# Sparse attention by pairs of heads, with four-deep score, weight and transpose buffers

### Which function is being tuned?

```python
s_c = jnp.einsum('bgrqd,bgnd->bgrqn', qc, k_cmp) * scale
p_c = masked_softmax(s_c, cmp_end[None, :] <= t[:, None])
o_c = jnp.einsum('bgrqn,bgnd->bgrqd', p_c, v_cmp)
...
s_s = jnp.einsum('bgrqd,bgqkd->bgrqk', qc, k_s) * scale
p_s = masked_softmax(s_s, tok <= t[:, None])
o_s = jnp.einsum('bgrqk,bgqkd->bgrqd', p_s, v_s)
...
s_w = jnp.einsum('bgrqd,bgkd->bgrqk', qc, kw) * scale
p_w = masked_softmax(s_w, mask_w)
o_w = jnp.einsum('bgrqk,bgkd->bgrqd', p_w, vw)
...
return g[0] * o_c + g[1] * o_s + g[2] * o_w
```

### What was edited?

The units are taken in the order j, b, h, so that units 2p and 2p+1 are the two heads of one tile and branch. Scores and values are issued by pair: each of the two matmul shapes for the one head and then for the other, before the next shape. The buffers `nS`, `nP` and `nPT` are four deep, `nS` and `nPT` at other addresses, and scores use four PSUM banks. Scores run two pairs ahead of the transposes; the values of a pair are issued ahead of the next scores. The compressed weights are made before the loop, and their transposes go with those of units 0 to 7 into the same bank.

```diff
-        nS, nP, nPT = (_sm[:, 768 * n:768 * n + 768].rearrange("p (b n) -> p b n", b=2) for n in range(3))
+        nP = _sm[:, 0:1536].rearrange("p (b n) -> p b n", b=4)
+        nS = y[:].rearrange("p k t -> p (k t)")[:, 0:1536].rearrange("p (b n) -> p b n", b=4)
+        nPT = scr[:, 2560:4096].rearrange("p (b n) -> p b n", b=4)
...
-        UNITS = [(j, h, b) for j in range(KD) for h in range(2) for b in range(2)]
+        UNITS = [(j, h, b) for j in range(KD) for b in range(2) for h in range(2)]
+        PAIRS = len(UNITS) // 2
...
+            def scores(p):
+                for n in (2 * p, 2 * p + 1):
+                    if n >= 4:
+                        pe.wait_ge(n_min, n - 3)
+                    elif n == 3:
+                        pe.wait_ge(n_csub, 2)
                 for qt in range(2):
+                    for n in (2 * p, 2 * p + 1):
+                        j, h, b = UNITS[n]
+                        ins = nc.tensor.matmul(score_bank(n)[:, P * qt:P * qt + P * (qt + 1)], nq[DH * h:DH * h + DH, j, P * qt:P * qt + P],
+                                               nk[DH * h:DH * h + DH, 2 + 2 * b + j // 4, 0:P * (qt + 1)], start=True, stop=True)
+                        if qt:
+                            ins.then_inc(n_s, 1)
...
             def turned(n):
                 pe.wait_ge(n_p, n + 1)
...
+                if 2 <= n < 10:
+                    pe.wait_ge(n_cpt, n - 1)
                 dst = (acc[3], stat)[n % 2]
                 for at_, src in ((0, 0), (P, P), (2 * P, 2 * P)):
-                    ins = nc.tensor.transpose(dst[:, at_:at_ + P], nP[:, n % 2, src:src + P], ident[:])
+                    ins = nc.tensor.transpose(dst[:, at_:at_ + P], nP[:, n % 4, src:src + P], ident[:])
+                if n < 8:
+                    h, t, qt = n // 4, n // 2 % 2, n % 2
+                    pe.wait_ge(n_cp, h + 1)
+                    ins = nc.tensor.transpose(dst[:, 3 * P:4 * P], npc[:, h, 2 * qt + t, :], ident[:])
                 ins.then_inc(n_pt, 1)
...
+            def values(p):
+                for n in (2 * p, 2 * p + 1):
+                    j, h, b = UNITS[n]
+                    if b == 0 and j >= 2:
+                        pe.wait_ge(m_lo, 8 + j - 1)
+                        nc.tensor.matmul(mix[j % 2][DH * h:DH * h + DH, 0:SEQ], nvc[:, 2 * (j // 4) + h, j % 4, :], npct[:, h, j // 4, :],
+                                         start=True, stop=False)
+                for part in range(2):
+                    for n in (2 * p, 2 * p + 1):
+                        j, h, b = UNITS[n]
+                        g = 2 * (j // 4) + h
+                        dst = mix[j % 2][DH * h:DH * h + DH]
+                        if part == 0:
+                            pe.wait_ge(n_ptc, n + 1)
+                            nc.tensor.matmul(dst[:, 0:SEQ], nvt[:, b, DH * g:DH * g + DH], nPT[:, n % 4, 0:SEQ], start=(b == 0 and j < 2), stop=False)
+                        else:
+                            nc.tensor.matmul(dst[:, P:SEQ], nvt[:, b, 256 + DH * g:256 + DH * g + DH], nPT[:, n % 4, SEQ:SEQ + P],
+                                             start=False, stop=(b == 1 and j >= 2)).then_inc(n_o, 1)
...
+            for p in range(PAIRS + 1):
+                if p:
+                    values(p - 1)
+                if p == 4:
+                    pe.wait_ge(n_cpt, 8)
                     for j in range(2):
                         for h in range(2):
                             ins = nc.tensor.matmul(mix[j][DH * h:DH * h + DH, 0:SEQ], nvc[:, h, j, :], npct[:, h, 0, :], start=False, stop=True)
                         ins.then_inc(n_oc, 1)
+                if p + 2 < PAIRS:
+                    scores(p + 2)
+                if p < PAIRS:
+                    turned(2 * p)
+                    turned(2 * p + 1)
...
+            exps(0)
+            exps(1)
+            for p in range(PAIRS):
+                for n in (2 * p + 2, 2 * p + 3):
+                    if n < len(UNITS):
+                        exps(n)
+                for n in (2 * p, 2 * p + 1):
+                    act.wait_ge(n_pt, n + 1)
+                    if n >= 4:
+                        act.wait_ge(n_o, n - 3)
+                    src = (acc[3], stat)[n % 2]
+                    nc.scalar.activation(nPT[:, n % 4, :], src[:, 0:384], ACT.Copy).then_inc(n_ptc, 1)
+                    if n < 8:
+                        nc.scalar.activation(npct[:, n // 4, n // 2 % 2, P * (n % 2):P * (n % 2) + P], src[:, 3 * P:4 * P], ACT.Copy).then_inc(n_cpt, 1)
...
+        def score_bank(n):
+            return (acc[1], acc[2], mix[2], acc[0])[n % 4]
...
+            least(0)
+            least(1)
+            compressed(0)
+            compressed(1)
+            for p in range(PAIRS):
...
+                for n in (2 * p + 2, 2 * p + 3):
+                    if n < len(UNITS):
+                        least(n)
+                normal(2 * p)
+                normal(2 * p + 1)
```

More of the change, by code:

```diff
@@ L486, in build @@
             sem("n_" + s) for s in ("mask", "tr", "vt", "gt", "hid", "pos", "gelu", "comp", "kc", "vc"))
-        n_cs, n_cexp, n_csub, n_cp, n_ct, n_cpt = (sem("n_" + s) for s in ("cs", "cexp", "csub", "cp", "ct", "cpt"))
+        n_cs, n_cexp, n_csub, n_cp, n_cpt = (sem("n_" + s) for s in ("cs", "cexp", "csub", "cp", "cpt"))
         n_s, n_min, n_exp, n_p, n_pt, n_ptc, n_o = (sem("n_" + s) for s in ("s", "min", "exp", "p", "pt", "ptc", "o"))
@@ L643, in nsa_pe @@
             ins.then_inc(n_cs, 1)
[L645 to L650, removed]
-                for qt in range(2):
-                    ins = nc.tensor.matmul(acc[(n + 1) % 3][:, P * qt:P * qt + P * (qt + 1)], nq[DH * h:DH * h + DH, j, P * qt:P * qt + P],
-                                           nk[DH * h:DH * h + DH, 2 + 2 * b + j // 4, 0:P * (qt + 1)], start=True, stop=True)
-                ins.then_inc(n_s, 1)
+            def scores(p):
[4 more added lines that the diff above has]
+                        pe.wait_ge(n_csub, 2)
+                for qt in range(2):
+                    for n in (2 * p, 2 * p + 1):
[4 more added lines that the diff above has]
+                            ins.then_inc(n_s, 1)
             def turned(n):
@@ L661, in turned @@
                     pe.wait_ge(n_vt, 2)
+                if 2 <= n < 10:
+                    pe.wait_ge(n_cpt, n - 1)
                 dst = (acc[3], stat)[n % 2]
                 for at_, src in ((0, 0), (P, P), (2 * P, 2 * P)):
-                    ins = nc.tensor.transpose(dst[:, at_:at_ + P], nP[:, n % 2, src:src + P], ident[:])
-                ins.then_inc(n_pt, 1)
[L667 to L688, removed]
+                    ins = nc.tensor.transpose(dst[:, at_:at_ + P], nP[:, n % 4, src:src + P], ident[:])
[3 more added lines that the diff above has]
+                    ins = nc.tensor.transpose(dst[:, 3 * P:4 * P], npc[:, h, 2 * qt + t, :], ident[:])
@@ L764, in exps @@
                 act.wait_ge(n_min, n + 1)
-                if n >= 2:
-                    act.wait_ge(n_pt, n - 1)
+                if n >= 4:
+                    act.wait_ge(n_pt, n - 3)
                 for qt in range(2):
                     s = slice(P * qt, P * qt + P * (qt + 1))
-                    act.wait_ge(n_p, n - 1) if n >= 2 else None
-                    nc.scalar.activation(nP[:, n % 2, s], nS[:, n % 2, s], ACT.Exp, scale=-1.0, bias=nstat[:, 2 * (n % 2) + qt:2 * (n % 2) + qt + 1],
-                                         accum_out=nstat[:, 8 + 2 * (n % 2) + qt:9 + 2 * (n % 2) + qt]).then_inc(n_exp, 1)
+                    at_ = 2 * (n % 4) + qt
+                    nc.scalar.activation(nP[:, n % 4, s], nS[:, n % 4, s], ACT.Exp, scale=-1.0, bias=nstat[:, at_:at_ + 1],
+                                         accum_out=nstat[:, 48 + at_:49 + at_]).then_inc(n_exp, 1)
@@ L785, in nsa_act @@
                     attn_hi(act, 0, n_oc, 1)
                     attn_hi(act, 1, n_oc, 2)
-                elif n % 4 == 0 and n > 8:
-                    attn_hi(act, n // 4 - 1, n_o, n)
+                elif p % 2 == 0 and p > 4:
+                    attn_hi(act, p // 2 - 1, n_o, 2 * p)
             attn_hi(act, KD - 1, n_o, len(UNITS))
@@ L901, in least, with normal @@
                 dve.wait_ge(n_s, n + 1)
-                dve.wait_ge(n_mask, 4)
-                if n >= 2:
-                    dve.wait_ge(n_exp, 2 * n - 2)
+                if n >= 4:
+                    dve.wait_ge(n_exp, 2 * n - 6)
                 for qt in range(2):
                     s = slice(P * qt, P * qt + P * (qt + 1))
-                    ins = nc.vector.tensor_tensor_reduce(nS[:, n % 2, s], acc[(n + 1) % 3][:, s], nmask[:, s], 1.0, 3e38, ALU.add,
-                                                         ALU.min, nstat[:, 2 * (n % 2) + qt:2 * (n % 2) + qt + 1])
+                    ins = nc.vector.tensor_tensor_reduce(nS[:, n % 4, s], score_bank(n)[:, s], nmask[:, s], 1.0, 3e38, ALU.add,
```

(22 more changed lines are left out.)

### What did one profiled run look like?

One profiled execution on the slowest core, in us unless ns is written; L12 is line 12 of the kernel. 1 busy time (PEld: TensorE's weight loads), 2 busy tenths in 40 slices (PEclk: granted clock), 3 DMA queues, 4 the chain that ended last, 5 costly groups with the idle time before them and its releaser, 6 DMA issues.

```text
span 1936.8 us, 33026 instructions
## 1 busy us (share of the span) xinstructions
PE 1869.9 (97%) x13492; PEld 1728.8 (89%) x13492; DVE 1247.2 (64%) x2120; ACT 918.1 (47%) x1581; POOL 115.0 (6%) x150
## 2 busy tenths in 40 slices
PE   6989998999999999999999999999999999999997
PEld 5979997887569998999998879999999997589997
DVE  6867668764458666766555327765576658657664
ACT  7545444442455445544445325444554544445452
POOL 1001004200001000100000011000100010000000
PEclk9999999996599999999998989999999999889999
DMA  4214555540005556555533204555355561025553
GB/s 151 77 44 169 185 187 201 185 142 34 1 1 185 185 185 204 179 175 174 192 135 121 78 31 164 174 175 185 132 197 186 191 205 61 33 88 195 185 195 122
DMA packets 76038, 276.35 MB, mean 143 GB/s; under 512 B 8496, under 2 KB 9520, under 8 KB 75760
## 3 DMA queue, kind: packets, MB, share of 16 engines
q1 hardware_dynamic: 75168, 270.57, 40.8%
q0 software_dynamic: 288, 2.30, 0.4%
q10 hardware_dynamic: 432, 1.38, 0.2%
HBM read 273.16 MB, written 1.05 MB: 142 GB/s over the span
## 4 chain that ended last, share of the span: by engine, by line
PE 90%; DVE 6%; ACT 3%; DMA 1%; issue 1%; DVEq 0%; SPq 0%; ACTq 0%
PE acc L1562 42%; PE mix L1562 18%; PE acc L1558 5%; PE mix L265 3%; PE acc L1559 2%; PE acc L1582 2%; PE acc L652 2%; DVE wl L1806 1%; DMA arrived<-in_w 1%; PE mix L676 1%; PE acc L1067 1%; PE stat L1613 1%; PE acc L1636 1%; DVE xl L1818 1%; PE mix L1636 1%
## 5 line engine op out<-in xcount | busy, mean ns | idle before, releaser
L1806 DVE TENSOR_TENSOR wl<-arrived,wh 128x1024 fp32r<-128x1024 f32 x514 | 638.8, 1244 | 400.5 <-ACT wh L1682 389.0
L1682 ACT ACTIVATE wh<-arrived 128x1024 fp32r<-128x1024 f32 x514 | 541.7, 1057 | 588.9 <-DMA arrived<-in_w 587.9
L1562 PE MATMUL acc<-xh,wh 128*128 128x256 f32 (+1 forms) x1512 | 432.5, 286 | 0.0
L1562 PE MATMUL acc<-xh,wl 128*128 128x256 f32 (+1 forms) x1512 | 430.3, 285 | 0.0
L1562 PE MATMUL acc<-xl,wh 128*128 128x256 f32 (+1 forms) x1512 | 429.9, 284 | 0.0
L1562 PE MATMUL acc<-hx,wh 128*128 128x256 f32 (+1 forms) x1664 | 304.4, 284 | 0.0
L1562 PEld LDWEIGHTS acc<-xh,wh 128*128 128x128 f32 x1512 | 286.8, 190 | 5.1 <-issue 4.5
L1562 PEld LDWEIGHTS acc<-xh,wl 128*128 128x128 f32 x1512 | 287.0, 190 | 0.0
L1562 PEld LDWEIGHTS acc<-xl,wh 128*128 128x128 f32 x1512 | 285.9, 189 | 0.2
L1562 PE MATMUL mix<-xh,wh 128*128 128x256 f32 (+1 forms) x968 | 278.7, 288 | 1.5 <-DVE wl L1806 0.9
L1562 PE MATMUL mix<-xh,wl 128*128 128x256 f32 (+1 forms) x968 | 276.9, 286 | 0.0
(11 more groups left out here) (402 smaller groups left out, 2376.3 us busy)
## 6 DMA issues: line engine op xcount, KB each, us to landing
arrived<-in_w SPq DMA_DIRECT2D x514, 512.0 KB, 3.4
scr<-in_cmp_w POOLq DMA_DIRECT2D x1, 2048.0 KB, 9.0
x<-in_x ACTq DMA_DIRECT2D x2, 544.0 KB, 8.6
out<-x SPq DMA_DIRECT2D x8, 128.0 KB, 1.8
par<-in_par ACTq DMA_DIRECT2D x1, 259.0 KB, 4.4
scr<-in_positions POOLq DMA_DIRECT2D x1, 128.0 KB, 7.4
scr<-in_cmp_w POOLq DMA_DIRECT2D x1, 32.0 KB, 9.3
scr<-in_w_gate POOLq DMA_DIRECT2D x1, 32.0 KB, 2.5
```

Of the source, the lines that this page charges most:

```text
L1562: ins = nc.tensor.matmul(bank(name, t)[:, 0:L - c], w_part[:, h.slot, w], v_part[:, k, c:], start=(k == 0 and w_part is wh and v_part is h ...
L1682: nc.scalar.activation(wh[:, h.slot, :], raw(h.slot), ACT.Copy).then_inc(w_hi, 1)
L1806: nc.vector.tensor_tensor(wl[:, h.slot, :], raw(h.slot), wh[:, h.slot, :].bitcast(F32), ALU.subtract).then_inc(w_lo, 1)
```

### How fast was the old version?

| | |
|---|---|
| median of 3 runs | 1940.9 us (1938.9 to 1944.88) |
| profiled execution | 1938.55 us, span 1936.8 us |
| PE busy | 1869.9 us (97%) |
| DVE busy | 1247.2 us (64%) |
| ACT busy | 918.1 us (47%) |
| TensorE clock in 40 slices | 9999999996599999999998989999999999889999 |

### Faster or slower?

The kernel now needs 1.3% less time.

The changed kernel takes 1916.93 us (median of four runs, 1908.52 to 1917.86), the kernel before 1942.39 us beside it: a ratio of 0.9866, with an interval of 0.9838 to 0.9894. That is 25.5 us less, where 17 were forecast.

What follows compares the result with a forecast made beforehand. TensorE was taken to bound the pair stage and what follows; 10 us gained at full clock and 9 us at the lower clock, about 2 us lost at the start, sum 17 us less: 1924 us, range 1911 to 1943.

Steps and rivals of the forecast that it cites:

- the term for the lower clock: Pair stage of the sparse attention, clock at 0.50: about 2.3 us gained a pair, times four pairs 9 us.
- The size of the overlap: Pair stage at full clock: a third off scores, values and compressed value, 1.3 us a pair.
- The new wait: Between a pair's transposes and its values: ScalarE's copy of 0.49 us lies between, costing about 0.5 us a pair.
- The third: Saving read from the kernel before where heads alternate: 0.38 us an instruction against 0.56 on one half, same clock.
- The later start: Start of the pair stage: loses about 2 us, because VectorE makes both heads' compressed weights before the first unit.
- Nothing behind the stage takes it back: Behind the pair stage: the 17 us gain is kept in full, since TensorE bounds that part too.
- The way to end slower: Pair stage: interrupted matmul stretches keep the clock at 0.50, sixteen pairs 101 against 94 us, time about 1952 us; slower 0.15.

### Why was the prediction right in direction and too small in size?

The prediction said: TensorE bounds the pairs (a pair is the two heads of one tile and branch, a unit one of them), the heads overlap on the two halves of its array, and the time goes from 1941 to 1924 us. Measured were 25.5 us less, 1916.9 against 1942.4 us.

**The main cause is TensorE's clock.** In the kernel before it stayed at the lower level (0.50, 1.2 of 2.4 GHz) up to about 526 us, though TensorE had been busy without a break since 488 us; in the changed kernel it is up at 491.8 us. With the clock alone brought up early in the kernel before, by seven matmuls of which nobody reads the result, the time between the first and the last transposes falls from 88.7 to 69.5 us, 19.2 of the 30.7 us that the whole change takes off there. The early clock does not come from the overlap: with both units of a pair on the same half of TensorE's array it was up at about 489 us too. It came in all six kernels with the order by pairs, the four-deep buffers and the compressed weights ahead of the loop, one trace of each. Which of these brings it up was not isolated.

**The overlap is second.** The two heads of a tile use the two halves of the array. With the two units of a pair on the same half, and all else as changed, scores take 1.50 us a pair instead of 0.86, two pairs 8.77 instead of 7.70 us, and the stage 8.5 us more. The time is 1922.8 us, a ratio of 0.9926 (0.9898 to 0.9954) against 0.9866 (0.9838 to 0.9894); two kernels that kept the overlap and changed only the order of issue had 0.9889 and 0.9885 (0.9854 to 0.9919 together), so the time alone hardly tells them apart, and the trace does. The remaining 3 us of the 30.7 (69.5 to 66.5) go to the order by pairs and the deeper buffers together. The three shares are differences between neighbouring kernels, so each holds in that order of taking them.

**In the time of the whole kernel the clock is about half.** An estimate: the length of an execution times its mean granted clock is what it would last at full clock, if waits are counted like work. In 13 runs of the kernel before it is 1844 to 1849 us, though their times go from 1932.5 to 1945.7 us, so most of that spread is the clock's. In the four runs of the changed kernel it is 1832 to 1836 us. So about 12 us of the gain are less work and waiting, and the rest is the mean clock, 0.953 before and 0.959 after. With the overlap taken away it is 1842.5 us on average, 8.7 us more, near the 8.5 us of the stage. The higher clock is not the luck of one run: ten runs of the kernel before with the added matmuls, and ten with both units of a pair on one half, had 0.959 on average too. But the kernel before comes to it at times by itself: two of 19 further runs had 0.961 and 0.962 and took 1925 us, and no trace shows where they gained it.

**The step that failed** is the term for the lower clock. It was taken that four pairs would still run at 0.50, and be 9 us cheaper by overlap; in fact about one did, and in the stage the early clock was worth about twice that by itself.

**The size of the overlap** was taken as a third of scores and values, 1.3 us a pair, and half a microsecond was taken off for a new wait for ScalarE's copy. Scores lost one half (1.70 to 0.86). Values with the compressed value, the wait for the copy included, lost more than a quarter (2.03 to 1.47 us, the mean of two neighbouring pairs). That is 1.40 us a pair, of which waits for VectorE took back 0.57. Net 0.8 us a pair was forecast at full clock and 0.83 came (4.68 to 3.85): the right sum, but by luck, as it is made up otherwise. Two readings behind it were off. The third comes from merged lines whose length includes the run-out of the last instruction; by their starts it is 0.37 against 0.46 us, a fifth. And at the lower clock twice 1.3 us less the wait is 2.1 us a pair, not 2.3.

**The new wait** for ScalarE's copy between transposes and values is there: up to 0.5 us, 3.4 us in 11 times between 500 and 540 us. A larger one was not forecast: VectorE stands still for 10.9 us in five times in the same 40 us. ScalarE and VectorE each make one part of the attention output for the product behind the stage; VectorE's part comes ahead of the next row minima in its order, and waits for ScalarE's. With that part put behind the row minima two pairs took 6.57 instead of 7.70 us. So the pairs were no longer bound by TensorE alone.

**The later start** of the pairs, with both heads' compressed weights made first, was forecast at 2 us; the first transposes come about 4 us later, the second unit's about 2.

**"Nothing behind the stage takes it back" was wrong.** That was said because TensorE bounds the rest too. The output product behind the stage starts at 548.5 instead of 577.6 us, 29.1 us earlier, of which 1.4 had been there ahead of it, and the span is 20.8 us shorter. The windows of the same 200 us of the linear attention say where some 8 us went, in the kernel before, the changed one, and the one with VectorE's split moved:

```profile
982.00:1182.00 200.00, 189.28 (x1250) 170.47 (x1249) 97.87 (x156) 79.75 (x131) 16.93 (x15) 0.91 0.28 96
```

```profile
954.00:1154.00 200.00, 189.99 (x1195) 168.28 (x1194) 92.80 (x149) 78.61 (x128) 15.28 (x14) 0.87 0.27 92
```

```profile
948.00:1148.00 200.00, 189.06 (x1250) 170.21 (x1248) 98.10 (x156) 79.98 (x132) 16.63 (x15) 0.91 0.28 96
```

The mean clock there is 0.91, 0.87 and 0.91, though not one instruction of that part was changed, and 1250, 1195 and 1250 matmul instructions fit in, in proportion to the clock. The last of the three, with 0.91, kept its whole lead: it reaches this part 34 us earlier than the kernel before, and its span is 34.2 us shorter. Why the clock fell otherwise there was not tried; in the other kernels of the series it was 0.85 to 0.90. The kernel before with early clock lost there too, at 0.86: its output product starts 15.2 us earlier, and its span is only 6.5 us shorter.

**The way to end slower** that was named, the clock held at 0.50 through all pairs by shorter stretches of matmuls, did not come about: the changed pairs leave TensorE idle part of the time and still kept the clock at 1.00. In one of the kernels with pairs it fell once, for 3.4 us.

### What carries over to other kernels?

Where an engine is busy all the time, look at its clock before its work: here some 35 us at half speed cost the stage more than all of the overlap gave, and a few matmuls that nobody reads ended it. But count such a gain at the end of the kernel: of 19 us in the stage, 6 to 9 us were left there. To see what an overlap is worth, give both partners the same half of the array; changing the order of issue did not take it away. And when the bound engine gets faster, look through the order of the next one for a wait placed ahead of work that is ready.

### What did the runs show of the hardware?

Two fp32 matmuls of 64 rows on the two halves of the array start 0.01 us apart and run at the same time: eight instructions in 0.86 us, against 1.50 us on one half. The Trainium skill, "TensorEngine Tiling (Array Packing)", Key Properties, says that tiles work independently and can run weight loads and matmuls in parallel; this trace agrees.

Not expected: the second head's first matmul also starts 0.01 us behind the first head's first when both matmuls of the first head stand ahead of it in the program. The Trainium skill, "TensorE: Matmul & The Clock Gate", Part 3 on packing small matmuls, calls matmuls a "strict FIFO, no reordering" in start and end; by the starts of this trace that holds within one half of the array only, and the trace decides here. The kernel before shows it once as well: at 518.11 us a matmul of the compressed value starts 0.01 us behind a value matmul on the other half, ahead of a second value matmul that stands before it in the program (519.01 us).

Also not expected: in the changed kernel the clock rose to 1.00 after TensorE had been busy for 6.44 of the last 10 us (idle from 483.6 to 487.15 us, then busy without a break), and in the kernel before it did not rise in 38 us in which TensorE was busy throughout. Up to the rise the changed kernel had run values and scores for 2.7 us without a transpose between (489.0 to 491.8 us). But in the kernel before such a stretch of 3.0 us (510.4 to 513.4 us) did not bring the clock up, nor did 11.4 us of scores without a break (472.4 to 483.8 us), while its rise at 526 us came 3.5 us behind a stretch of 4.8 us (518.1 to 522.9 us). What makes the difference stays open.
